# Gated two-branch decoder trunk on 8 cores: order of the first slabs, masks and constants at the start, and of the last norm

**Profiler page.** How to read it: one execution, slowest core, us unless ns; L and a number is a source line. 1 busy time by engine, 2 the same in 40 slices (tenths; PEclk the granted TensorE clock), 3 DMA queues, 4 the chain that set the end, 5 groups by cost and what they waited for, 6 DMA issues and landing times.

```text
span 3444.5 us, 58636 instructions; the slowest of 8 cores (3420.1 to 3444.5 us)
## 1 busy us (share of the span) xinstructions
PE 3285.4 (95%) x16448; PEld 1493.4 (43%) x16448; DVE 2440.7 (71%) x5213; ACT 1820.7 (53%) x4115; POOL 1096.7 (32%) x1052
## 2 busy tenths in 40 slices
PE   5999999999999999999999999999999999999997
PEld 2444444444444444444444444444444444444443
DVE  3566767667777767776677866677767777777777
ACT  4454454655555655546555555545565455555543
POOL 1243241323322333313333223333233333232353
PEclk9999999999999999999999999999999999999998
DMA  9868856655746657566675566664557655576553
GB/s 183 197 194 164 246 171 173 202 178 173 213 162 197 178 181 225 159 184 167 193 217 173 178 185 173 214 208 140 180 176 223 203 169 177 172 210 209 159 164 110
DMA packets 329689, 635.53 MB, mean 185 GB/s; under 512 B 243360, under 2 KB 243872, under 8 KB 273952
## 3 DMA queue, kind: packets, MB, share of 16 engines
q1 hardware_dynamic: 324336, 602.74, 57.0%
q0 software_dynamic: 4320, 28.58, 5.3%
q10 hardware_dynamic: 720, 0.46, 0.0%
HBM read 540.74 MB, written 61.87 MB: 175 GB/s over the span
## 4 chain that ended last, share of the span: by engine, by line
PE 64%; DVE 11%; issue 8%; ACT 8%; DMA 5%; POOL 2%; SPq 1%; DVEq 0%; ACTq 0%; POOLq 0%
PE ps L464 33%; PE ps L518 11%; PE ps L613 10%; PE ps L536 4%; DMA xres<-x 3%; PE ps L562 2%; DVE tRa L1065 2%; DMA PT<-Pq 2%; ACT Pq L765 2%; PE ps L586 2%; DVE xres L1087 1%; ACT xbf L674 1%; DVE gbT L985 1%; PE ps L504 1%; DVE PT L1045 1%
## 5 line engine op out<-in xcount | busy, mean ns | idle before, releaser
L464 PE MATMUL ps<-xT,ring 128*128 128x512 bf16 x8016 | 1861.3, 381 | 42.3 <-ACT tRa L868 36.6
L464 PEld LDWEIGHTS ps<-xT,ring 128*128 128x128 bf16 x8016 | 777.1, 98 | 978.1 <-issue 94.5
L1330 POOL TENSOR_TENSOR Pq<-Pq,rcp 128x512 bf16<-128x512 bf16 x256 | 261.3, 1041 | 1379.0 <-DVE rcp L1025 1379.0
L765 ACT ACTIVATE Pq<-ps,nmx 128x128 bf16<-128x128 f32 x1024 | 371.5, 376 | 235.5 <-DVE nmx L1003 233.7
L518 PE MATMUL ps<-ring,tRb 128*128 128x512 bf16 x2016 | 448.5, 380 | 15.5 <-DVE tRb L1068 14.6
L1288 POOL TENSOR_TENSOR xres<-xres,gb 128x512 f32<-128x512 f32 x264 | 340.6, 1290 | 38.4 <-POOL xres L1286 0.9
L1286 POOL TENSOR_TENSOR xres<-xres,gb 128x512 f32<-128x512 f32 x264 | 344.6, 1305 | 0.0
L518 PEld LDWEIGHTS ps<-ring,tRb 128*128 128x128 bf16 x2016 | 194.7, 98 | 255.0 <-issue 33.3
L1000 DVE TENSOR_REDUCE nmx<-ps 128x2 f32<-128x256 f32 x512 | 217.7, 425 | 53.9 <-DVE ps L996 1.4
L613 PE MATMUL ps<-gbT,ring 128*128 128x512 bf16 x1024 | 233.9, 379 | 0.1
L996 DVE COPY_PREDICATED ps<-upper,ps 128x256 f32<-128x256 uint16 x496 | 209.1, 422 | 32.9 <-PE ps L562 31.4
(11 more groups left out here) (134 smaller groups left out, 3769.4 us busy)
## 6 DMA issues: line engine op xcount, KB each, us to landing
ring<-ws SPq DMA_DIRECT2D x376, 1024.0 KB, 6.1
xres<-x SPq DMA_DIRECT2D x64, 512.0 KB, 8.3
y<-xres SPq DMA_DIRECT2D x60, 512.0 KB, 5.7
stg<-x SPq DMA_DIRECT2D x56, 512.0 KB, 5.2
ring<-wpk POOLq DMA_DIRECT2D x18, 1024.0 KB, 17.4
ws<-ring SPq DMA_DIRECT2D x18, 1024.0 KB, 14.0
ring<-ws SPq DMA_DIRECT2D x29, 512.0 KB, 3.7
gb<-wpk POOLq DMA_DIRECT2D x3, 1024.0 KB, 12.5
```

Source lines behind the costliest of these rows:

```text
L464: i = e.matmul(ps[b][:], sl[:, kc, col * 128:(col + 1) * 128], xT[:, kc, :], start=kc == 0, stop=kc == 7)
L765: e.activation(out=Pq[:, q, hk * 4 + c, :], in_=o[:, hk, 1, :], func=AF.Exp, scale=0.125, bias=nmx[:, q, i:i + 1], accum_out=den[:, q, i:i ...
L1330: e.tensor_tensor(out=p, in0=p, in1=r.unsqueeze(2).to_broadcast([128, 4, 128]), op=ALU.mult).then_inc(pn_ev.sem)
```

**Starting point.**

| what | us |
|---|---|
| two timed runs | 3444.92, 3452.83 (median 3448.88) |
| the profiled execution | 3446.06 |
| its span, core 5 (slowest) | 3444.5 |
| spans of cores 0 to 7 | 3437.2, 3428.4, 3432.4, 3427.7, 3420.1, 3444.5, 3441.1, 3427.0 |
| mean granted TensorE clock by core | 0.990 to 0.994 |

**Computes.**

```python
x = layernorm(x)                                    # (16, 4096, 1024)
for l in range(2):
    h = x @ w_in[l] + b_in[l]                       # q k v g_a u v_b g_b r_a r_b
    y_a = window_attention(q, k, v, sinks[l]) * silu(g_a)         # 8 heads, 2 kv heads, window 128
    v_n = layernorm(gelu(v_b))                                    # 512 wide
    y_b = gelu(u) * (tril(w_s[l]) @ v_n + b_s[l]) * silu(g_b)     # chunks of 128, 4 groups
    m = sigmoid(r_a) * (y_a @ p_a[l]) + sigmoid(r_b) * (y_b @ p_b[l])
    x = layernorm(alpha * x + m @ w_out[l] + b_out[l])
```

**Patch.** At the start: slab 0 waits for blocks 0 and 1 of tile 0 only, and slab 3 for blocks 0 and 1 of tile 1. Tile 1 of x is asked for once slab 0 (no longer slab 1) has landed. `sgu_mask(0)` moves from ahead of ("start", 2) to ("vb", 3), `sgu_consts(0)` from ("u", 1) to ("2vb", 0); `sgu_mask(1)` from ("2gb", 0) to ("r", 2), `sgu_consts(1)` from ("2gb", 2) to ("r", 5). VectorE makes the statistics of all four blocks of tile 0 before both shifts. The first turning uses banks 5 and 6 in turn.

In the last norm: GpSimd makes the powers of blocks 2 and 3 before its third gain and does three pieces, (0, 0), (0, 1), (1, 0); VectorE does five, (1, 1), (2, 0), (2, 1), (3, 0), (3, 1). ScalarE's norms of the two pieces fall away, and it issues the writes of (1, 1), (2, 1) and (3, 1).

```diff
--- before.py
+++ after.py
@@ -67,7 +67,7 @@
 
 
 
-    POOLS = {"A": (0, 1, 2), "S": (3, 4, 5), "G": (5, 6, 7), "W": (0, 1, 2, 3, 4), "X": (5,), "O": (6,), "T": (7,),
+    POOLS = {"A": (0, 1, 2), "S": (3, 4, 5), "G": (5, 6, 7), "W": (0, 1, 2, 3, 4), "X": (5,), "X0": (5, 6), "O": (6,), "T": (7,),
              "S2": (3, 4, 5, 7), "Q2": (0, 1, 2, 3, 4, 5, 7), "W2": (0, 1, 2, 3, 4, 5, 6, 7)}
 
     def __init__(self):
@@ -224,7 +224,7 @@
     smp, smv = sb("sm_p", [128, 3, 4]), sb("sm_v", [128, 3, 4])
     smi = [sb("sm_i%d" % i, [128, 3, 4]) for i in range(2)]
     ps = [es.enter_context(nc.psum_tensor("ps%d" % i, [128, 512], F32)) for i in range(8)]
-    psX = ps[5][:].bitcast(BF16)
+    psX = {b: ps[b][:].bitcast(BF16) for b in (5, 6)}
     psP = ps[7][:].bitcast(BF16)
 
     def flat(t):
@@ -465,14 +465,14 @@
             i.then_inc(mm.sem)
 
         def turn_x(s, kc2):
-            b, freed = banks.take("X", ("t", s, kc2), x_ev(s, 2 * kc2 + 1))
+            b, freed = banks.take("X" if s else "X0", ("t", s, kc2), x_ev(s, 2 * kc2 + 1))
             if freed:
                 w.wait_ge(*freed)
             for h in range(2):
                 kc = 2 * kc2 + h
                 for j in range(4):
                     w.wait_ge(*xb_ev(s, j))
-                    i = e.transpose(out=psX[:, h * 512 + j * 128:h * 512 + (j + 1) * 128],
+                    i = e.transpose(out=psX[b][:, h * 512 + j * 128:h * 512 + (j + 1) * 128],
                                     in_=xbf[:, j, kc * 128:(kc + 1) * 128], identity=ident[:])
             i.then_inc(t_mm.sem)
 
@@ -617,10 +617,8 @@
             for s1, kc2 in turn_at(s, here):
                 if here[0] == "u":
                     turn_x(s1, kc2)
-            if s == 0 and here == ("u", 1):
+            if s == 0 and here == ("2vb", 0):
                 sgu_consts(0)
-            if s == 0 and here == ("2gb", 2):
-                sgu_consts(1)
             if here == last_pv(s):
                 pv(s, 3)
 
@@ -649,6 +647,8 @@
             for i in range(16):
                 features(s, S_RA + i // 4, i % 4, ("r", s, i), r_mm, r_ev(s, i), pool="A")
                 attn(s, i)
+                if s == 0 and i == 5:
+                    sgu_consts(1)
             for m in range(8):
                 merge(s, S_PB, m)
                 if m % 2:
@@ -718,7 +718,7 @@
             w.wait_ge(*t_mm(s, kc2))
             for h in range(2):
                 kc = 2 * kc2 + h
-                e.activation(out=xT[:, kc, :], in_=psX[:, h * 512:(h + 1) * 512], func=AF.Identity,
+                e.activation(out=xT[:, kc, :], in_=psX[banks.of["t", s, kc2]][:, h * 512:(h + 1) * 512], func=AF.Identity,
                              bias=gT(gi + 1, kc), scale=gT(gi, kc)).then_inc(x_ev.sem)
 
         def x_gain(s, kc2):
@@ -879,14 +879,14 @@
                 kv_part(s + 1)
 
         s = NS - 1
-        for i, (j, h) in enumerate(((0, 0), (0, 1), (1, 0), (1, 1), (2, 0))):
+        for i, (j, h) in enumerate(((0, 0), (0, 1), (1, 0))):
             d = xres[:, s % 2, j, h * 512:(h + 1) * 512]
             w.wait_ge(*fnb_ev(0, j))
             norm(d, d, smp, j).then_inc(fin_ev.sem)
-        w.wait_ge(*fz_ev(0, 1))
-        d = xres[:, s % 2, 3, 512:1024]
-        r0 = stages[s][0] * 512 + 3 * 128
-        e.dma_start(out=y_d[r0:r0 + 128, 512:1024], in_=d).then_inc(d_yf[7], 16)
+        for i, (j, h) in enumerate(((1, 1), (2, 1), (3, 1))):
+            w.wait_ge(*fz_ev(0, (0, 2, 4)[i]))
+            r0, c = stages[s][0] * 512 + j * 128, slice(h * 512, (h + 1) * 512)
+            e.dma_start(out=y_d[r0:r0 + 128, c], in_=xres[:, s % 2, j, c]).then_inc(d_yf[2 * j + h], 16)
 
     def vector(e):
         w = Waits(e)
@@ -1098,9 +1098,9 @@
                             w.wait_ge(d_xr[1][j], 16)
                         x_stats(1, j0, xres[:, 1, :, :])
                         x_shift(1, j0)
-                if here == ("u", 1):
+                if here == ("2vb", 0):
                     sgu_consts(0)
-                if here == ("2gb", 2):
+                if here == ("r", 5):
                     sgu_consts(1)
                 if here == ("2ga", 1):
                     resid_bias(0)
@@ -1134,6 +1134,7 @@
             for j in (j0, j0 + 1):
                 w.wait_ge(d_xr[0][j], 16)
             x_stats(0, j0, xres[:, 0, :, :])
+        for j0 in (0, 2):
             x_shift(0, j0)
         e.memset(row0[:], 0.0).then_inc(vo.up())
         w.wait_ge(vo.sem, vo.n)
@@ -1237,16 +1238,20 @@
                             op0=ALU.add).then_inc(fva_ev.sem)
             if j in (1, 2):
                 finish(j - 1)
-        finish(2)
         w.wait_ge(d_row[2], 32)
+        centre(1, 1)
+        centre(2, 0)
+        w.wait_ge(vo.sem, vo.n)
+        scale(1, 1)
+        scale(2, 0)
+        centre(2, 1)
         centre(3, 0)
+        w.wait_ge(vo.sem, vo.n)
+        scale(2, 1)
+        scale(3, 0)
         centre(3, 1)
         w.wait_ge(vo.sem, vo.n)
-        scale(3, 0)
         scale(3, 1)
-        centre(2, 1)
-        w.wait_ge(vo.sem, vo.n)
-        scale(2, 1)
 
     def gpsimd(e):
         w = Waits(e)
@@ -1258,7 +1263,7 @@
                     continue
                 l, k = slabs.key[n]
                 if n in (0, 3):
-                    for j in range(4):
+                    for j in range(2):
                         w.wait_ge(d_xr[n // 3][j], 16)
                 was = slabs.before[n]
                 if was is not None:
@@ -1298,7 +1303,9 @@
                 for j0 in (0, 2):
                     if here == ("vb", j0 + 1):
                         x_rstd(1, j0)
-                if here == ("2gb", 0):
+                if here == ("vb", 3):
+                    sgu_mask(0)
+                if here == ("r", 2):
                     sgu_mask(1)
             for s1, j in gain_at(s, here):
                 i = 2 * (stages[s1][1] + 1)
@@ -1360,7 +1367,6 @@
                         base=0, channel_multiplier=1).then_inc(msk_ev.sem)
         e.affine_select(out=tri[:, 1, :], in_=tri[:, 1, :], pattern=[[1, 128]], compare_op=ALU.is_ge, fill=0.0,
                         base=0, channel_multiplier=-1).then_inc(msk_ev.sem)
-        sgu_mask(0)
         cast(("start", 2))
         kv_part(0)
         for s in range(NS):
@@ -1419,10 +1425,8 @@
         last_gain(0, 0)
         last_gain(0, 1)
         last_rstd(2)
+        last_rstd(3)
         last_gain(1, 0)
-        last_gain(1, 1)
-        last_rstd(3)
-        last_gain(2, 0)
 
     def sync(e):
         w = Waits(e)
@@ -1543,7 +1547,7 @@
 
         for j in range(4):
             x_again(0, j)
-        w.wait_ge(*landed(1))
+        w.wait_ge(*landed(0))
         for j in range(4):
             x_again(1, j)
         scratch(0)
@@ -1598,13 +1602,15 @@
             r0, c = stages[s][0] * 512 + j * 128, slice(h * 512, (h + 1) * 512)
             e.dma_start(out=y_d[r0:r0 + 128, c], in_=xres[:, s % 2, j, c]).then_inc(d_yf[2 * j + h], 16)
 
-        for i, (j, h) in enumerate(((0, 0), (0, 1), (1, 0), (1, 1), (2, 0))):
+        for i, (j, h) in enumerate(((0, 0), (0, 1))):
             w.wait_ge(*fg_ev(0, i))
             put_half(j, h)
-        w.wait_ge(*fz_ev(0, 0))
+        w.wait_ge(*fz_ev(0, 1))
+        put_half(2, 0)
+        w.wait_ge(*fg_ev(0, 2))
+        put_half(1, 0)
+        w.wait_ge(*fz_ev(0, 3))
         put_half(3, 0)
-        w.wait_ge(*fz_ev(0, 2))
-        put_half(2, 1)
         for j in range(4):
             w.wait_ge(d_y[0][j], 16 * (NT // 2))
             w.wait_ge(d_y[1][j], 16 * (NT // 2 - 1))
```

**Effect.** About level: a run takes 0.3% less time than it did.

The ratio of the changed kernel to the kernel before is 0.997, with a 95% interval of 0.9959 to 0.998: of some 3446 us about 10.3 less (6.9 to 14.1). Executions in which the cores of a die ran at a lower clock are left out of all ratios here, and so are such cores of a profile; those of the changed kernel that count lie between 3431 and 3440 us. The forecast was 8.2 us less and 3439.5 us; 3430 to 3447 holds them.

The account below looks back on a forecast made before the run. TensorE, busy 95% of the span, was taken as the bound, so gains come from its gaps or the tail: head -6.2 and last norm -2.0 give -8.2 us, forecast 3439.5 us, range 3430 to 3447.

Parts of the forecast that it names:

- 1, slabs and statistics: Start: first slab asked for 3.3 us sooner, worth 0; statistics before shifts, net +0.1 us; x delay 0, bounds 0 to +4.
- 2, two banks: First turning: evacuation every 1.45 us instead of 2.70 us rounds, so q starts 3.7 us sooner, bounds 2.0 to 4.0.
- rival (b): Start: TensorE at full clock sooner in q, and a smaller clock cost at the third u tile; 3436 us, chance 0.14.
- 3, the slab of u: Second tile: slab lands at 45, its wait goes; x is late instead, low clock costs +1.9 us, bounds 0 to +3.
- forecast gap of 9 us: After two u tiles: TensorE's 5.25 us slab wait and shorter waits become one wait for the second tile's x.
- 4, constants: Layer 0's move worth 0; layer 1's to r5 removes the wait near 100 us, -4.8, with +0.4 in the score chain.
- sum of the head: Everything ahead of the last norm: -1.8 - 4.8 + 0.4 = -6.2 us.
- 5, last norm: End of kernel: earlier powers and five pieces on VectorE finish at 3440.0 instead of 3441.99; -2.0 us, bounds +1.0 to -3.4.
- 1.5 us that I derived from it: Last norm: gain instead of 2.0 if ten VectorE and two GpSimd operations go end to end under the exclusive port lock.
- (a): Rival, small cut: second-tile chain and clock eat the turning's gain, r5 costs 2, tail gives 1; 3443.5 us, chance 0.20.
- (c): Rival, slower: q's slab takes DMA engines from blocks 2 and 3 of first x; up to about 3450 us, chance 0.04.
- (d): Rival: waits go as said but another core is slowest; time still falls by 5 us or more, inside the range.

Follow-up runs that it names:

- run with the write-back late: Changed kernel with the second tile's x statistics, powers and shifts ahead of the v tiles, plus the v slab's write-back behind u's slab; ratio to before 0.9963.
- slabs in front alone: Kernel before with only earlier slab gates, tile 1 behind slab 0, layer 0's mask and constants later, statistics before shifts; ratio to before 0.9996.
- run with the second x early: Changed kernel with statistics, powers and shifts of the second tile's x ahead of the v tiles, norms at the v tiles; ratio to before 0.9962.
- run with the power first: Kernel before with only GpSimd's power of block 3 ahead of three gains, pieces shared as before; last matmul to end 17.54 us on core 0, before 16.85 mean.

**Why the prediction was right, and where not.**

**1, slabs and statistics.** On core 5 x was not held up (block 3 by 13.1), and ScalarE's norms of the four blocks ended 0.3 us sooner instead of 0.1 later. On single cores it was: block 3 landed at 14.6 us on core 7 of the changed kernel instead of 12.3, and at 16.4 on core 1 of the run with the write-back late, where q began at 30.7. In the mean of the cores it landed at 12.6 to 13.7 us in the nine kernels that ask for the first slab early, and at 12.5 to 12.7 in the five that do not. That this part is worth 0 by itself was wrong in a way I had not looked for: it shortens the loads of layer 1's constants and takes the wait for them (the gating stage 2.75 us sooner with the slabs in front alone).

**2, two banks.** 4.4 us on core 5, 4.2 in the mean, of 3.7; on core 5 q's matmuls took 10.15 instead of 11.26 us besides, a part of rival (b).

**3, the slab of u: the step that failed.** The slab that was to land at 45, with 4 us of cover, was there at 51.5, and TensorE waited 2.7 us on core 5 (1.4 to 7.7 on the eight). Two terms were mis-sized. The second block of tile 1 came at 35.9 instead of 34, so the slab was asked for at 36.4. And 10.3 us was the time of a slab asked for at 47.3, when x and the constants' loads had landed and the write-back was through at 48.9; asked for at 36.4 it ran beside loads and write-back and took 15.1. The Trainium skill, DMA: Bandwidth & Descriptors (Queues, rings and completion order), which I had weighed for x and not for this slab, says that an engine takes turns between its queues; the 10.2, 14.1 and 15.7 us of the same transfer, by what ran beside it, agree. On core 5 it cost nothing, since the chain of the second tile ended later still: 61.93, forecast 61.7. The forecast gap of 9 us came in three pieces, 2.7 for the slab and 5.4 and 0.9 for the second tile's x, and the u tile at half clock (3.62 us, forecast 3.4) was there; the run with the second x early shows that this chain was the bound. A wait for v's bias row, 1.9 us on core 5 and 0.9 on core 6, I had not seen at all: it is asked for behind the v slab on GpSimd's queue, and TensorE comes to it 4 us sooner. The run with the two banks alone has it on six cores, up to 2.1 us.

**4, constants.** Their total on core 5 was right (gating stage 7.1 us sooner, forecast 7.8; 1.05 us at r5, 0.3 us more wait in the scores, where 0.4 was forecast). The 4.8 us that I gave to the move are too many even in the kernel before, where it gives 3.2 (4.3 less the 1.05, cores 0 to 3). In the changed kernel most of them are the first part's, by the working in "Slabs in front, alone": both open the same wait. That the sum of the head came out is therefore luck in part: part 1 was put at 0 and part 4 held its gain as well.

**5, last norm.** 2.17 us of 2.0. Four operations beside GpSimd took 4.65 us, forecast 4.8, and six alone 4.3, forecast 4.5. The 4.65 are not four at 1.2, though: two were not lengthened at all (0.71 each) and two took 1.6, so that term was right by luck. The Trainium skill, SBUF — State Buffer (SBUF: two separate sides), calls the port pair an exclusive lock. The 1.5 us that I derived from it do not follow from my own rates: ten operations at 0.75, two of GpSimd at 1.27 and the 0.4 make 10.4 us, a gain of 0.9. In the run with the power first, pairs of one operation of each engine come every 1.7 us; end to end they would be 0.72 + 1.27 = 2.0. So the two hold each other up for most of the time, and the trace does not show them strictly end to end.

**Rivals.** (a) and (b) lay to both sides; of (b) about 1 us came. (c) came in small: some 4 us on single cores, 0 to 1 us in the mean of the cores. (d), another core slowest, was so, and as said without consequence.

**What to carry to other kernels.**

Before adding up the gains of edits, ask for each gap which absolute time ends it (a landing) and which relative one (a chain): two banks gave nothing while two landings stood behind them, and some 4 to 6 us by the marks when these were out of the way. Two edits that each open the same wait may not both be counted. A transfer's time is that of its neighbours: take it from a row with the same ones beside it, and when one is moved out of the way, look at what it will then stand behind. Where VectorE and GpSimd work on the same fp32 rows, a piece given to GpSimd is not free for VectorE; an order that sets both to work at once can lose.

**What was not expected of the hardware.**

256 KB copied from one row to all partitions took 14.0 to 16.5 us on the cores of the kernel before, where it was asked for at about 30 and the slabs after its landing; 16.2 to 38.3 us in the changed kernel, where the slabs are asked for while it is under way; and 36.8 to 39.5 us behind the slabs. The slab of u, 1 MB in bf16 (2 MB read), took 8.1 to 19.6 us over all runs, by its company. After 5.4 us of idling the next eight feature matmuls ran at 0.43 us; after 2.7 us on the same core the sixteen before them took 3.61 us, 0.22 each. That is no rule: after 2.67 us on core 0 of the run with the second x early fifteen took 5.30 us, and after 4.74 us on core 0 of the changed kernel sixteen took 6.07.
